# Input projection from fp16 parts and remainders, with the fills' weights split on GpSimd

### What is the reference?

```python
D_MODEL = 1024; SEQ = 1024; N_META = 16        # 1040 rows, padded in front to 9 tiles of 128
# columns of w_in: q 512, k 128, v 128, iq 256, ik 32, iw 8   (1064: the attention's)
#                  hq, hf, hi, hg 512 each; ga, gh 1024 each  (4096: the rest)

def hybrid_layer(h, attn_norm_g, w_in, ...):
    xn = rmsnorm(h, attn_norm_g)
    proj = xn @ w_in                            # float32
    (q, k, v, iq, ik, iw, hq, hf, hi, hg, ga, gh) = jnp.split(proj, ..., axis=-1)
    att = dsa_attention(rope(q), rope(k), v, rope(iq), rope(ik), iw, L)   # top 256 keys by the indexer
    hgr = hgrn2(hq, hf, hi, lb) ...             # normalized, gated by silu(hg)
    mix = sigmoid(ga) * (att @ w_up_attn) + sigmoid(gh) * (hgr @ w_up_hgrn)
    h = h + mix @ w_out
    return h + moe(rmsnorm(h, ffn_norm_g), ...)  # 4 of 32 experts, weights 1024 x 1024, three each
```

### What does the change do?

Operands of the projection become pairs of fp16: the value rounded to fp16 (part 0) and the remainder (part 1), the weights first multiplied by 256. Each float32 product step becomes three fp16 products into the same bank: part x part, part x remainder, remainder x part. The results are scaled by 1/256 as they are taken out. In the projection stage ScalarE makes the parts and VectorE the remainders, of rows and of weights. In the attention stage GpSimd scales, rounds and subtracts the weights, a half chunk (four row groups of 512 columns) at a time; the raw weights have one chunk's room instead of two. `FILL_NS` goes from 860 to 650, which shifts steps between the places.

```diff
@@ -51,8 +51,10 @@
 IDX_SCALE = float(IDX_DIM ** -0.5) * float(IDX_HEADS ** -0.5)
 ATT_SCALE = float(HD) ** -0.5
 K_SEL = min(256, L // 4)
+WS = 256.0
+PARTS_XW = ((0, 0), (0, 1), (1, 0))
 ROUNDS = K_SEL // 8
-FILL_NS = 860
+FILL_NS = 650
 assert ROUNDS % ATT_HEADS == 0
 MASKED = -3.0e38
 TAKEN = -3.3e38
@@ -138,6 +140,7 @@
         rstd = sb("p_rstd", [P, NT])
         xn = sb("p_xn", [P, 2, D])
         w = sb("p_w", [P, 2, KT, CW])
+        wp = sb("p_wp", [P, 2, 2, KT, CW], F16)
         NB = 6
         stage = sb("p_stage", [P, NB, CW])
         tp = ctx.enter_context(nc.psum_tensor("p_tp", [P, 2, 512], F32))
...
@@ -166,6 +171,7 @@
         block = ctx.enter_context(nc.Block())
 
         LAG = 3
+        SPLIT_AT = {1: 0, 4: 1, NT + 2: 2, 2 * NT + 2: 3}
 
         @block.sync
         def _(sp):
@@ -200,7 +206,7 @@
         def _(pool):
             for u in range(CHUNKS):
                 if u >= 2:
-                    pool.wait_ge(s_mm, (u - 1) * NT)
+                    pool.wait_ge(s_lo, u - 1)
                 pool.dma_start(w[:, u % 2, :, :], w_in[:, :, u * CW:(u + 1) * CW]).then_inc(s_w[u % 2], 16)
 
         @block.scalar
@@ -208,16 +214,23 @@
             act.preload_act_table_set("sqrt_and_others")
 
             def take_turned(t):
-                act.wait_ge(s_tp, 2 * t + 1)
-                act.copy(xnT[:, 0:4, t * P:(t + 1) * P],
-                         tp[:, 0, :].rearrange("p (k t) -> p k t", k=4)).then_inc(s_tpa, 1)
+                for half in range(2):
+                    act.wait_ge(s_tp, 2 * t + half + 1)
+                    act.copy(xnT[:, 0, 4 * half:4 * half + 4, t * P:(t + 1) * P],
+                             tp[:, half, :].rearrange("p (k t) -> p k t", k=4)).then_inc(s_xh, 1)
+
+            def split_hi(u):
+                act.wait_ge(s_w[u % 2], 16 * (u // 2 + 1))
+                if u >= 2:
+                    act.wait_ge(s_mm, (u - 1) * NT)
+                act.activation(wp[:, u % 2, 0, :, :], w[:, u % 2, :, :], ACT.Copy, scale=WS).then_inc(s_hi, 1)
 
             def evacuate(n):
                 b = n % NB
                 act.wait_ge(s_mm, n + 1)
                 if n >= NB:
                     act.wait_ge(s_st[b], 16 * (n // NB))
-                act.copy(stage[:, b, :], acc[:, b, 0:CW]).then_inc(s_eva, 1)
+                act.activation(stage[:, b, :], acc[:, b, 0:CW], ACT.Copy, scale=1.0 / WS).then_inc(s_eva, 1)
 
             for t in range(NT):
                 act.wait_ge(s_h[t], 16)
@@ -228,28 +241,42 @@
                 act.activation(rms[:, t:t + 1], ms[:, t:t + 1], ACT.Sqrt).then_inc(s_rms, 1)
                 if t:
                     take_turned(t - 1)
+                if t in SPLIT_AT:
+                    split_hi(SPLIT_AT[t])
                 if t >= LAG and (t - LAG) % 2 == 0:
                     evacuate(t - LAG)
             take_turned(NT - 1)
             for n in range(NT - LAG, CHUNKS * NT):
                 if n % 2 == 0:
                     evacuate(n)
+                if n in SPLIT_AT and n >= NT:
+                    split_hi(SPLIT_AT[n])
 
         @block.vector
         def _(dve):
             dve.memset(h_rows[:, 0, :], 0.0).then_inc(s_zero, 1)
 
             def take_turned(t):
-                dve.wait_ge(s_tp, 2 * t + 2)
-                dve.tensor_copy(xnT[:, 4:8, t * P:(t + 1) * P],
-                                tp[:, 1, :].rearrange("p (k t) -> p k t", k=4)).then_inc(s_tpv, 1)
+                for half in range(2):
+                    k = slice(4 * half, 4 * half + 4)
+                    dve.wait_ge(s_xh, 2 * t + half + 1)
+                    dve.tensor_tensor(xnT[:, 1, k, t * P:(t + 1) * P],
+                                      tp[:, half, :].rearrange("p (k t) -> p k t", k=4),
+                                      xnT[:, 0, k, t * P:(t + 1) * P], ALU.subtract).then_inc(s_xl, 1)
+
+            def split_lo(u):
+                dve.wait_ge(s_hi, u + 1)
+                dve.scalar_tensor_tensor(out=wp[:, u % 2, 1, :, :].rearrange("p k f -> p (k f)"),
+                                         in0=w[:, u % 2, :, :].rearrange("p k f -> p (k f)"), scalar=WS,
+                                         in1=wp[:, u % 2, 0, :, :].rearrange("p k f -> p (k f)"),
+                                         op0=ALU.mult, op1=ALU.subtract).then_inc(s_lo, 1)
 
             def evacuate(n):
                 b = n % NB
                 dve.wait_ge(s_mm, n + 1)
                 if n >= NB:
                     dve.wait_ge(s_st[b], 16 * (n // NB))
-                dve.tensor_copy(stage[:, b, :], acc[:, b, 0:CW]).then_inc(s_evv, 1)
+                dve.tensor_scalar(stage[:, b, :], acc[:, b, 0:CW], 1.0 / WS, None, ALU.mult).then_inc(s_evv, 1)
 
             for t in range(NT):
                 dve.wait_ge(s_ssq, t + 1)
@@ -265,20 +292,24 @@
                                          in1=g_bc[:, :], op0=ALU.mult, op1=ALU.mult).then_inc(s_xn, 1)
                 if t:
                     take_turned(t - 1)
+                if t in SPLIT_AT:
+                    split_lo(SPLIT_AT[t])
                 if t >= LAG and (t - LAG) % 2 == 1:
                     evacuate(t - LAG)
             take_turned(NT - 1)
             for n in range(NT - LAG, CHUNKS * NT):
                 if n % 2 == 1:
                     evacuate(n)
+                if n in SPLIT_AT and n >= NT:
+                    split_lo(SPLIT_AT[n])
 
         @block.tensor
         def _(pe):
             def turn(t):
                 pe.wait_ge(s_xn, t + 1)
-                for half, taken in ((0, s_tpa), (1, s_tpv)):
+                for half in range(2):
                     if t >= 1:
-                        pe.wait_ge(taken, t)
+                        pe.wait_ge(s_xl, 2 * t + half - 1)
                     for j in range(4):
                         k = half * 4 + j
                         last = pe.transpose(tp[:, half, j * P:(j + 1) * P], xn[:, t % 2, k * P:(k + 1) * P],
@@ -289,18 +320,18 @@
                 u, t = divmod(n, NT)
                 b = n % NB
                 if t == 0:
-                    pe.wait_ge(s_w[u % 2], 16 * (u // 2) + 16)
+                    pe.wait_ge(s_lo, u + 1)
                 if u == 0:
-                    pe.wait_ge(s_tpa, t + 1)
-                    pe.wait_ge(s_tpv, t + 1)
+                    pe.wait_ge(s_xl, 2 * t + 2)
                 if n >= NB:
                     if n % 2 == 0:
                         pe.wait_ge(s_eva, (n - NB) // 2 + 1)
                     else:
                         pe.wait_ge(s_evv, (n - NB) // 2 + 1)
                 for k in range(KT):
-                    last = pe.matmul(acc[:, b, 0:CW], xnT[:, k, t * P:(t + 1) * P], w[:, u % 2, k, :],
-                                     start=(k == 0), stop=(k == KT - 1))
+                    for p, (xp, wq) in enumerate(PARTS_XW):
+                        last = pe.matmul(acc[:, b, 0:CW], xnT[:, xp, k, t * P:(t + 1) * P], wp[:, u % 2, wq, k, :],
+                                         start=(k == 0 and p == 0), stop=(k == KT - 1 and p == 2))
                 last.then_inc(s_mm, 1)
 
             turn(0)
@@ -358,7 +389,8 @@
         rinv = sb("a_rinv", [P, ATT_HEADS])
         pT = sb("a_pT", [P, 2, NT, P])
         att = sb("a_att", [P, 2, ATT_HEADS * HD])
-        fw = sb("a_fw", [P, 2, KT, FW])
+        fraw = sb("a_fraw", [P, 2, KT // 2, FW])
+        fw = sb("a_fw", [P, 2, 2, KT, FW], F16)
         FST = 3
         fst = sb("a_fst", [P, FST, FW])
         ps_x = ctx.enter_context(nc.psum_tensor("a_ps_x", [P, 3, 512], F32))
...
@@ -508,19 +543,37 @@
         def _(pool):
             w_in = io["w_in"][0].rearrange("(kt p) n -> p kt n", p=P)
 
-            def load_chunk(c):
-                pool.dma_start(fw[:, c % 2, :, :], w_in[:, :, C_HQ + c * FW:C_HQ + (c + 1) * FW]).then_inc(s_fw[c % 2], 16)
+            def load_half(c, half):
+                if c < FCHUNKS:
+                    pool.dma_start(fraw[:, half, :, :], w_in[:, 4 * half:4 * half + 4, C_HQ + c * FW:C_HQ + (c + 1) * FW]
+                                   ).then_inc(s_fw[half], 16)
+
+            def split_half(c, half):
+
+                k = slice(4 * half, 4 * half + 4)
+                raw = fraw[:, half, :, :].rearrange("p k f -> p (k f)")
+                pool.wait_ge(s_fw[half], 16 * (c + 1))
+                pool.tensor_scalar(raw, raw, WS, None, ALU.mult).then_inc(s_fsc, 1)
+                pool.wait_ge(s_fsc, 2 * c + half + 1)
+                hi, lo = (fw[:, c % 2, part, k, :].rearrange("p k f -> p (k f)") for part in range(2))
+                pool.tensor_copy(hi, raw).then_inc(s_fhi, 1)
+                pool.wait_ge(s_fhi, 2 * c + half + 1)
+                pool.tensor_tensor(lo, raw, hi, ALU.subtract).then_inc(s_flo, 1)
+                pool.wait_ge(s_flo, 2 * c + half + 1)
+                load_half(c + 1, half)
 
             def store_unit(u):
                 c, t = unit_at[u]
                 pool.wait_ge(s_fe, u + 1)
```

(36 more changed lines are left out.)

### What does the profiler show before the change?

How to read it: one execution, slowest core, us unless ns; L and a number is a source line. 1 busy time by engine, 2 the same in 40 slices (tenths; PEclk the granted TensorE clock), 3 DMA queues, 4 the chain that set the end, 5 groups by cost and what they waited for, 6 DMA issues and landing times. The chain is left out here.

```text
span 3035.3 us, 62425 instructions
## 1 busy us (share of the span) xinstructions
PE 2601.3 (86%) x25017; PEld 1985.3 (65%) x25017; DVE 1922.2 (63%) x2664; ACT 1436.4 (47%) x2042; POOL 288.8 (10%) x352
## 2 busy tenths in 40 slices
PE   7939999999998677879993399999999999999960
PEld 6824554444455444434442399999999999999960
DVE  3025677776773245312224388888888899999946
ACT  2012222222212333112221377878888899989941
POOL 0010000000000000000001411110111011000013
PEclk9959999999999756589996699999999999999985
DMA  4281333011100311122212599999999999999957
GB/s 169 74 269 39 95 95 92 28 52 49 55 26 21 105 52 48 73 82 93 88 63 77 184 334 328 326 321 344 347 349 347 353 391 402 400 398 395 409 186 286
DMA packets 172974, 595.12 MB, mean 196 GB/s; under 512 B 21472, under 2 KB 27368, under 8 KB 171816
## 3 DMA queue, kind: packets, MB, share of 16 engines
q1 hardware_dynamic: 140680, 488.03, 44.5%
q0 software_dynamic: 32160, 105.25, 9.9%
HBM read 510.51 MB, written 82.72 MB: 195 GB/s over the span
## 5 line engine op out<-in xcount | busy, mean ns | idle before, releaser
L1874 DVE SCALAR_TENSOR_TENSOR e_w<-e_raw,e_w 128x2048 f16<-128x2048 f32 x384 | 875.9, 2288 | 150.2 <-ACT e_w L1870 145.9
L1870 ACT ACTIVATE e_w<-e_raw 128x2048 f16<-128x2048 f32 x384 | 738.6, 1936 | 142.2 <-PE e_acc L2025 99.4
L2025 PE MATMUL e_acc<-e_xT,e_w 128*128 128x128 f16 (+2 forms) x12288 | 764.1, 224 | 5.6 <-DVE e_w L1874 2.0
L2025 PEld LDWEIGHTS e_acc<-e_xT,e_w 128*128 128x128 f16 x12288 | 754.1, 98 | 7.8 <-DVE e_w L1874 2.4
L2025 PE MATMUL e_acc<-e_a,e_w 128*128 128x128 f16 (+2 forms) x6144 | 385.6, 225 | 3.5 <-DVE e_a L2121 3.5
L2025 PEld LDWEIGHTS e_acc<-e_a,e_w 128*128 128x128 f16 x6144 | 376.8, 98 | 3.7 <-DVE e_w L1874 3.7
L822 PE MATMUL a_ps_x<-a_fw,xnT 128*128 128x512 f32 x576 | 269.7, 599 | 0.0
L822 PE MATMUL a_ps_l<-a_fw,xnT 128*128 128x512 f32 x512 | 239.1, 600 | 4.6 <-ACT a_fst L716 4.6
L627 DVE CUSTOM_DVE_ANT_0 a_lg<-a_ps_l,a_drop 128x144 f32<-128x144 f32 (+7 forms) x64 | 49.6, 774 | 252.0 <-PE a_ps_l L786 207.5
L604 DVE MAX8 a_top<-a_score 128x8 f32<-128x272 f32 (+6 forms) x224 | 188.6, 842 | 5.8
L605 DVE MATCH_REPLACE8 a_score<-a_top,a_score 128x272 f32<-128x272 f32 (+6 forms) x224 | 184.9, 825 | 0.0
(11 more groups left out here) (276 smaller groups left out, 2814.0 us busy)
## 6 DMA issues: line engine op xcount, KB each, us to landing
e_raw<-in_w_gate SPq DMA_DIRECT2D x128, 1024.0 KB, 8.1
e_raw<-in_w_up SPq DMA_DIRECT2D x128, 1024.0 KB, 6.7
e_raw<-in_w_down SPq DMA_DIRECT2D x128, 1024.0 KB, 7.5
scratch_y<-a_start SPq DMA_DIRECT2D x8, 2400.0 KB, 19.2
scratch_proj<-a_fst POOLq DMA_DIRECT2D x68, 256.0 KB, 2.3
a_fw<-in_w_in POOLq DMA_DIRECT2D x8, 2048.0 KB, 9.1
m_gate<-scratch_proj SPq DMA_DIRECT2D x8, 1024.0 KB, 4.9
scratch_y<-e_yr POOLq DMA_DIRECT2D x16, 512.0 KB, 7.7
```

The source lines that it names most:

```text
L1870: act.activation(w[:, n % RING, 0, :, :], raw[:, n % RAW, :, :], ACT.Copy, scale=WS).then_inc(s_hi, 1)
L1874: dve.scalar_tensor_tensor(out=w[:, n % RING, 1, :, :].rearrange("p k f -> p (k f)"), in0=raw[:, n % RAW, :, :].rearrange("p k f -> p (k f ...
L2025: last = pe.matmul(bank[:, o:o + cap], w[:, n % RING, wp, k, f * P:(f + 1) * P], x[:, s * KPB + k, xp, 0:cap], start=first, stop=done)
```

### How long did it take before?

| what | value |
|---|---|
| time, median of 3 runs | 3043.04 us (3037.7 to 3052.28) |
| profiled execution, its own time | 3037.78 us |
| its span in the profile | 3035.3 us |
| TensorE (PE) busy | 2601.3 us, 86% |
| VectorE (DVE) busy | 1922.2 us, 63% |
| ScalarE (ACT) busy | 1436.4 us, 47% |
| GpSimd (POOL) busy | 288.8 us, 10% |

### What did the forecast say?

The prediction took TensorE to bound the input projection. About 23 us off the first stage and 117 - 32 = 85 us off the attention made 108 us, giving 2936 us, range 2905 to 2972.

### Did it help?

New time over old: 0.9629, so faster.

The changed kernel takes 2928.52 us (median of 4 runs, 2925.79 to 2934.45), the kernel before 3040.37 us beside it; the ratio is 0.9629, with a 95% interval of 0.9606 to 0.9653. The profiled execution has a span of 2926.7 us against 3035.3 us, so 108.6 us are to be found in the two traces.

What follows compares the result with a forecast made beforehand.

Steps and rivals of the forecast that it cites:

- the forecast sum: Whole kernel: about 23 us off the first stage plus net 85 us off the attention, 108 us in all.
- the 12 us for hidden waits: Attention: VectorE's share rises from 75% to near 90%, so waits between heads are hidden worse, costing 12 us.
- the 20 us for the start: Attention start: GpSimd's splits of chunks 0 and 1 and the second load precede copies releasing blocks 2 and 3's keys.
- TensorE bounds the projection: Input projection: TensorE busy all of 50 to 150 us and 92 to 96% of most attention stretches.
- 117 us off the fills: Attention: 544 product steps each fall by 0.215 us, from 0.86 to 0.64 us, all on TensorE's path.
- The forecast price of an fp16 column: TensorE: about 0.42 ns a column, from experts' products of 62 ns; three products 0.33 us at 266 columns, 0.64 at 512.
- The first stage gains 32 us of products and loses about 9: First stage: 288 x 0.11 = 32 us off; about 4 us for first weight split, some 5 for turning rows; 23 remain.
- A half chunk costs GpSimd 2 + 2 + 4 us: Attention: 16 halves take GpSimd some 130 us of 700, hidden except at the start.
- VectorE's share goes from 75% to near 90%: Attention: VectorE's busy share rises this far and waits between heads are hidden worse, costing 12 us.
- The way to the other side: Attention: GpSimd's long splits slow VectorE's selection, VectorE sets the pace, units stored late; some 3070 us; slower overall 0.03.

### Why was the prediction right, and where its account was incomplete?

The time fell from 3040.37 to 2928.52 us. The main cause is that a float32 product step on TensorE, which takes two instructions of 0.43 us at 512 columns, became three fp16 products of about 0.215 us, in stretches where TensorE was nearly always busy. The run that shows it adds a fourth fp16 product to each fill step, puts back `FILL_NS`, which places the steps, and leaves all else changed: it takes 3041.82 us, 0.9988 of before, and its stretch from first to last fill is 788.0 us, against 785.2 us before and 679.9 us with three products. That the forecast sum, 108 us, came so near to the 108.6 us between the two profiled executions is in part luck: two of its terms, the 12 us for hidden waits and the 20 us for the start, have the right size with an incomplete account behind them.

- **TensorE bounds the projection, in its own stage and beside the attention.** Right. The forecast took 117 us off the fills by counting 0.86 us a step down to 0.64. The fills' busy time fell by 116.4 us, all of TensorE's in that stretch by 110.8 us, and the stretch by 105.3 us. The forecast price of an fp16 column, 0.42 ns, was read from the experts' products, which the same kernel already had, and it held: 0.34 us a step of three products at 266 columns, where 0.33 was counted, and 0.216 us a product at 512. The Trainium skill's page "FP8 and Floating Point Precision", section "TensorE Precision Notes", says that true float32 makes four passes, high and low parts each with each. The runs agree: four fp16 products to a step took as long as one float32 product.

- **The first stage gains 32 us of products and loses about 9 to the splits and the longer chain.** Right: it ends 22.2 us earlier, so 32 us less about 10. Its first product starts at 26.9 us instead of 22.2, because the first chunk's parts take ScalarE 1.98 us and VectorE 2.38 us more, and because each tile's rows are now taken out by ScalarE and then by VectorE.

- **The start of the attention loses 20 us to GpSimd's splits, because they stand in its order before the copies of blocks 2 and 3, which TensorE needs.** The size was right and so was the engine, but the mechanism was half of it. The loss is 20.4 us (66.0 to 86.4 us from GpSimd's first load of fill weights to the first fill); with the splits of the first two chunks made by ScalarE and VectorE the start took 68.3 us, so the splits on GpSimd cause it. The copies did come late: those of block 2 began 52.0 us after that first load instead of 39.4, those of block 3 78.6 us instead of 51.5. But a second chain, which the forecast left out, was as long. While GpSimd works on its long rows, some of VectorE's instructions last several times as long, the same 84 of them 50.9 us instead of 18.0; ScalarE waits for their results and TensorE for ScalarE. These waits of TensorE grew from 9.4 to 30.8 us. TensorE came to the keys of block 2 within 0.1 us of the end of their copies, and to those of block 3 1.5 us after it. Estimated from these times, taking the hold on VectorE away alone would give back about 1.5 us, and earlier copies alone almost nothing: both have to go, and no run took away one of them alone. The run with the same splits on GpSimd one block later in its order does not separate the two. Its start took 73.4 us, 13.0 us less, with the copies of block 2 earlier by 13.8 us and TensorE's waits on VectorE's chain shorter by 13.3 us.

- **A half chunk costs GpSimd 2 + 2 + 4 us, 130 us for all sixteen.** This term was too small. The scaling of 2048 float32 elements a row in place took 5.4 us on average; only the cast (1.9 us) and the subtraction (4.2 us) were as thought. So it is 11.5 us a half and 184 us in all. It was priced from short copies, which say nothing on another operation. In the stretch of the fills it did little harm, since GpSimd had the time: without the splits of chunks 2 to 7 that stretch was 676.2 us instead of 679.9.

- **VectorE's share goes from 75% to near 90%, and worse hidden waits cost 12 us.** The 12 us came out (117 less 12 forecast, 105.3 measured), in part by luck. In the two windows from which the 75% was read, 400 to 600 us, the share went from 76.5 and 74.6% to 92.7 and 85.7%, as forecast. Over the whole stretch it is lower: VectorE is busy 523.4 of 679.9 us, 77%, up from 65%. Some 16.5 us of its busy time over the stretch go with GpSimd's work: without GpSimd's arithmetic on chunks 2 to 7 it was 506.9 us. TensorE's idle time grew by only 5.5 us, and GpSimd's arithmetic is not why: without it on chunks 2 to 7 the idle time was 57.5 us, against 57.8 us with it and 52.3 us before. The other 6 us are busy time of its other work and a granted clock of 0.98 instead of 0.99 over the stretch, which the runs do not separate.

- **The way to the other side, GpSimd slowing VectorE's selection until VectorE sets the pace, for some 3070 us.** Half of its mechanism is real. VectorE is held, but the selection is not: MAX8 on 1040 elements took 1242 ns in both kernels. What is held are some instructions with two inputs in SBUF (the score sums of 144 elements, 378 ns before, 1586 ns after) and a TENSOR_SCALAR on 912 elements (629 ns, then 6275 ns). The Trainium skill's "GPSIMD Engine Reference", section "8. Key points", says that GpSimd shares its SBUF interfaces with VectorE and contends with instructions that have two SBUF inputs or run in a 2-port mode; the two-input rows agree with that, and MAX8, with one input, was untouched. The two operations of the selection, MAX8 and MATCH_REPLACE8, are 373.5 us of VectorE's work and take what they took, and from the first fill to the last VectorE did not set the pace. In the start of the attention it did hold TensorE, as told above.

### What carries over to other kernels?

Price a changed matmul by the columns that pass through TensorE and by a row of the same type in the same kernel, and then ask in each stretch whether TensorE sets the pace; here that gave the stretches where TensorE sets the pace within a few us. Work moved to an idle engine was nearly free in the steady part and dear at the stage's start. There it stood before the short copies that other engines wait for, and it held instructions of VectorE on which TensorE waits. Putting the splits behind the copies brought 13 us back, and giving them to ScalarE and VectorE 18. When a run is to tell two causes apart, look in its trace whether only one of them moved; here both moved together. When an experiment changes data, read it by stretches, since data-dependent stages after it may move more than what is being measured.

### What did the runs show of the hardware?

- GpSimd's in-place multiply of 128 x 2048 float32 by a constant took 5.40 us on average, its cast of the same elements to fp16 1.90 us, and its subtraction of an fp16 from a float32 array 4.20 us (16 of each). The multiply, with one input, was the slowest of the three.
- Some VectorE instructions that meet such GpSimd work can last several times longer: 36-element TENSOR_TENSORs averaged 1123 ns at one line of the program, against 187 ns before, and a single one of the start took 4.41 us.
- fp16 weight loads of 97 ns kept up with 266-column products that follow each other every 0.115 us or so (435 instructions in 50 us, turns included).
